# Constants written on the chip, another order of the first loads, and new places of fill products in a dilated-attention encoder on eight cores

**Profile.** How to read it: one execution, slowest core, us unless ns; L and a number is a source line. 1 busy time by engine, 2 the same in 40 slices (tenths; PEclk the granted TensorE clock), 3 DMA queues, 4 the chain that set the end, 5 groups by cost and what they waited for, 6 DMA issues and landing times.

```text
span 1357.9 us, 20764 instructions; the slowest of 8 cores (1353.2 to 1357.9 us)
## 1 busy us (share of the span) xinstructions
PE 1315.8 (97%) x6727; PEld 626.0 (46%) x6727; DVE 1004.2 (74%) x1638; ACT 758.8 (56%) x1269; POOL 96.4 (7%) x154
## 2 busy tenths in 40 slices
PE   4999999899999999999999999999999999999996
PEld 2555654444444444444444444444444444444445
DVE  2766668899687677676678789889777676677688
ACT  2667677897661652733767445543752733733753
POOL 3100001200000000000000000000000000000031
PEclk9999999899999999999999999999999999999999
DMA  9852429660022222223225132360122222223218
GB/s 256 177 145 70 110 56 190 193 170 0 1 47 47 47 41 39 46 47 61 49 78 134 23 63 42 61 163 1 32 47 34 45 47 47 48 36 58 47 32 233
DMA packets 30218, 103.99 MB, mean 77 GB/s; under 512 B 3888, under 2 KB 6304, under 8 KB 26912
## 3 DMA queue, kind: packets, MB, share of 16 engines
q0 software_dynamic: 16928, 58.99, 23.9%
q1 hardware_dynamic: 12496, 43.11, 10.2%
q10 hardware_dynamic: 688, 0.56, 0.1%
HBM read 131.63 MB, written 12.70 MB: 106 GB/s over the span
## 4 chain that ended last, share of the span: by engine, by line
PE 92%; DMA 3%; DVE 2%; issue 1%; ACT 1%; SPq 0%; POOL 0%; DVEq 0%; ACTq 0%; POOLq 0%
PE psum L402 92%; DMA arena<-wv 2%; DVE arena L420 1%; DVE arena L423 1%; DMA arena<-arena 1%; DMA outT<-arena 1%; DMA arena<-scr 0%; ACT arena L415 0%; SPq L436 0%; ACT arena L430 0%; DVE arena L432 0%; POOL arena L436 0%; ACT psum L415 0%; ACT arena L647 0%; DVE psum L420 0%
## 5 line engine op out<-in xcount | busy, mean ns | idle before, releaser
L402 PE MATMUL psum<-arena 128*128 128x512 bf16 (+5 forms) x6727 | 1315.8, 363 | 31.6 <-DMA arena<-cst 13.0
L402 PEld LDWEIGHTS psum<-arena 128*128 128x128 bf16 (+1 forms) x6727 | 626.0, 101 | 721.2 <-issue 78.4
L420 DVE TENSOR_TENSOR arena<-arena,psum 128x512 f32<-128x512 f32 (+2 forms) x340 | 232.0, 696 | 77.2 <-PE psum L402 71.9
L1120 DVE TENSOR_TENSOR arena<-arena 128x512 bf16<-128x512 bf16 (+1 forms) x444 | 222.2, 527 | 16.5 <-DMA arena<-win 4.8
L415 ACT ACTIVATE arena<-psum 128x512 bf16<-128x512 f32 (+2 forms) x284 | 185.5, 668 | 79.5 <-PE psum L402 69.1
L420 DVE TENSOR_TENSOR arena<-arena 128x512 f32<-128x512 f32 (+4 forms) x215 | 182.0, 872 | 29.0 <-ACT arena L415 10.4
L415 ACT ACTIVATE psum<-psum 128x512 f32<-128x512 f32 x144 | 84.0, 584 | 201.4 <-PE psum L402 193.3
L420 DVE TENSOR_TENSOR psum<-arena,psum 128x512 f32<-128x512 f32 x144 | 100.1, 695 | 121.8 <-PE psum L402 120.8
L423 DVE SCALAR_TENSOR_TENSOR arena<-arena 128x512 bf16<-128x512 f32 (+4 forms) x210 | 156.5, 789 | 21.0 <-ACT arena L415 19.6
L430 ACT COPY arena<-psum 128x512 f32<-128x512 f32 (+1 forms) x177 | 105.0, 595 | 118.0 <-PE psum L402 114.2
L430 ACT CAST arena<-psum 128x512 bf16<-128x512 f32 (+2 forms) x132 | 81.3, 620 | 68.6 <-PE psum L402 67.2
(11 more groups left out here) (28 smaller groups left out, 112.2 us busy)
## 6 DMA issues: line engine op xcount, KB each, us to landing
arena<-wup POOLq DMA_DIRECT2D x32, 512.0 KB, 6.3
arena<-wdn POOLq DMA_DIRECT2D x32, 512.0 KB, 6.2
arena<-xT SPq DMA_DIRECT2D x8, 1024.0 KB, 24.6
arena<-arena SPq DMA_DIRECT2D x30, 256.0 KB, 3.7
arena<-scr SPq DMA_DIRECT2D x28, 256.0 KB, 5.3
arena<-xT POOLq DMA_DIRECT2D x6, 1024.0 KB, 12.7
arena<-win POOLq DMA_DIRECT2D x12, 512.0 KB, 6.3
outT<-arena SPq DMA_DIRECT2D x12, 512.0 KB, 6.1
```

The costliest lines, as they stand in the source:

```text
L402: i = e.matmul(o, lhsT=l, rhs=r, start=s0, stop=s1, skip_group_check=True)
L420: return p.op(eng, lambda e: e.tensor_tensor(out=out, in0=in0, in1=in1, op=op), R, W, cost)
L1120: alts = [(e_, lambda e: e.tensor_tensor(out=out[0], in0=a[0], in1=b[0], op=op), c_dve(n, True) if e_ == "dve" else 0.25 + 0.002 * n) for ...
```

**Starting point.**

| | us |
|---|---|
| median of 3 runs | 1359.91 |
| lowest of 3 runs | 1359.69 |
| profiled execution, own time | 1359.46 |
| profiled execution, span of the slowest core | 1357.9 |
| spans of the eight cores | 1353.2 to 1357.9 |
| TensorE busy | 1315.8 (97%) |
| VectorE busy | 1004.2 (74%) |
| ScalarE busy | 758.8 (56%) |
| GpSimd busy | 96.4 (7%) |

**Reference program.**

```python
h = rms_norm(x, g0)                         # layer 0
q, k, v = split(h @ w_qkv)                  # 15 heads of 64, three groups of 5
q, k = rope(rms_norm(q)), rope(rms_norm(k))
# group g: centred window (128, 512, 2048) at dilation (1, 4, 16),
# the groups weighted by their softmax denominators per position and head slot
x = x + concat(o_g * w_g) @ w_o
x = x + relu(rms_norm(x) @ w_up)**2 @ w_down
b, c, u = split(rms_norm(x) @ w_in)         # layer 1
x = x + (b * conv3(c * u)) @ w_out
x = x + relu(rms_norm(x) @ w_up)**2 @ w_down
return rms_norm(x)
```

**Modification.** The two blocks of ones of the constants are written by VectorE instead of being loaded. The small vectors go on the SyncE queue ahead of x, and the first activation-table load no longer waits for them. The first q/k and v weights are issued after the first half tile of x has landed (`xl0[0]`) and not at once, and the next v weights, q/k weights and constants after the sixth half tile (`xl0[5]`, half tiles counted from 0) and not after the third tile (the same transfer as before). The sequence of the fill products, the priorities in the attention stage and constants of the model that orders the work are new. One tile of the last entry of `BY_ACT` (residual added by VectorE instead of being seeded by ScalarE) is taken out.

```diff
-FILL = 'p1 v10 p2 v11 p3 v20 v21 p4 p5 p6 p7'.split()
-AHEAD = [2, 0, 0, 1, 1, 0, 0, 2]
-PRI_P = [-1100, 3500, 4500, 6750, 5800, 2050, 5050, 6250]
-PRI_R = [4750, 3400, 3100, 3600, 1500, 3550, 5150, 5950]
-PRI_V = [0, -3890, 6410]
-PRI_F = {3: 15100, 5: 8100}
+FILL = 'p1 p2 v11 v10 p3 v20 v21 p4 p5 p6 p7'.split()
+AHEAD = [2, 0, 0, 1, 1, 1, 0, 2]
+PRI_P = [-1100, 1750, 5800, 5550, 4000, 5200, 4100, 7350]
+PRI_R = [2150, -50, -100, 5250, 1500, 3250, 6450, 5950]
+PRI_V = [0, -2890, 6210]
+PRI_F = {3: 18800, 5: 9900}
...
-BY_ACT = [[(2, 0), (2, 1), (3, 0), (3, 1)], [], [(2, 1), (1, 0), (3, 1), (3, 0), (2, 0)]]
+BY_ACT = [[(2, 0), (2, 1), (3, 0), (3, 1)], [], [(2, 1), (1, 0), (3, 1), (2, 0)]]
-OPEN = (2, 2)
+OPEN = (5, 5, 5)
+WQ0 = 0
...
-    LAT_PE, LAT_X, DMA_BW = 0.45, 0.2, 320e3
+    LAT_PE, LAT_X, DMA_BW = 0.45, 0.2, 340e3
...
-        free = {e: 0.0 for e in self.ENGS}
+        free = {e: 0.8 for e in self.ENGS}
...
-                rate = self.DMA_BW / len(on)
+                rate = (240e3 if clock < 12 else 310e3 if clock < 25 else self.DMA_BW) / len(on)
...
-        def MMS(mms, R, W, scale=1.0, each=None):
-            cost = cells = 0.0
+        def MMS(mms, R, W, scale=1.0, each=None, base=0.0):
+            cost, cells = base, 0.0
...
         p.pri = -1000
-        xl = [load_x_chunk(tt) for tt in range(4)]
-        DMA("act", sm.ap, sm_d, [], [sm.r()], "sm", 0, 128 * NSM * 4)
-        DMA("pool", cst.ap[:, 0:C_SEL], cst_d[:, 0:C_SEL], [], [cst.r(0, C_SEL)], "cst", 0, 128 * C_SEL * 4)
-        load_wq(0)
-        load_wv(0)
-        ACT(rst[0].ap[:, 0:1], sm.ap[:, S_EPS:S_EPS + 1], AF.Ln, [sm.r()], [rst[0].r(0, 2)], 1, ps=False)
+        for c, v in ((C_ON, 1.0 / 1024.0), (C_O1, 1.0)):
+            p.op("dve", lambda e, a=cst.ap[:, c:c + 128], v=v: e.memset(a, v), [], [cst.r(c, c + 128)], 0.2)
+        DMA("sp", sm.ap, sm_d, [], [sm.r()], "sm", 0, 128 * NSM * 4)
+        xl0 = []
+        for tt in range(4):
+            load_x_chunk(tt)
+        load_wq(0, xl0[WQ0])
+        load_wv(0, xl0[WQ0])
+        ACT(rst[0].ap[:, 0:1], cst.ap[:, C_O1:C_O1 + 1], AF.Ln, [CR1], [rst[0].r(0, 2)], 1, ps=False)
...
-        load_wv(1, xl[OPEN[0]])
-        load_wq(1, xl[OPEN[1]])
+        load_wv(1, xl0[OPEN[0]])
+        load_wq(1, xl0[OPEN[1]])
         DMA("pool", cst.ap[:, C_SEL:NCST], cst_d[:, C_SEL:NCST], [], [cst.r(C_SEL, NCST)], "cst2", 0,
-            128 * (NCST - C_SEL) * 4).deps.add(xl[OPEN[1]])
-        DMA("pool", bd64.ap, bd_d, [], [bd64.r()], "bd", 0, 1 << 16).deps.add(xl[3])
-        load_wv(2, xl[3])
-        load_wq(2, xl[3])
+            128 * (NCST - C_SEL) * 4).deps.add(xl0[OPEN[2]])
+        DMA("pool", bd64.ap, bd_d, [], [bd64.r()], "bd", 0, 1 << 16).deps.add(xl0[7])
+        load_wv(2, xl0[7])
+        load_wq(2, xl0[7])
...
-                ... wr, 0.8 if nl == 2 else 1.0)
+                ... wr, 0.66 if nl == 2 else 1.0)
...
-                    MMS(masks + mms, rd, wr, 1.0 if on_pe else 0.75)
+                    MMS(masks + mms, rd, wr, 1.0, {1: 0.083 if nl == 2 else 0.134, 4: 0.133, 16: 0.131}[D], 0.08 * len(masks))
```

More of the change, by code:

```diff
@@ L593, in load_x_chunk @@
                             "xh%d" % hf, 0, 1 << 20)
+                    xl0.append(d)
                 return d
@@ L788, in out_mms @@
                 MMS(mms, [P.r(), CR1] + [Vb[g].r(sl * 1024 + kt * 64, sl * 1024 + kt * 64 + 64) if nl == 2 else V1[g].r(kt * 128, kt * 128 + 128)
-                                      for (_, kt, _, _, _) in parts for (_, sl, _, _) in lanes], wr, 0.8 if nl == 2 else 1.0)
+                                      for (_, kt, _, _, _) in parts for (_, sl, _, _) in lanes], wr, 0.66 if nl == 2 else 1.0)
                 cur[1] = False
```

**Effect.** About level: a run takes 0.32% more time than it did.

The changed kernel took 1364.61 us (median of 9 runs) against 1360.03 us for the kernel before in the same runs: ratio 1.0032, 95% interval 1.0023 to 1.0041. It is slower by 0.3%, a small but measured loss, and 0.6 us above the range that was given.

A forecast was written before the change was run, and what follows sets the result against it. The prediction took TensorE, busy 1315.8 of 1357.9 us, to bound the kernel. From 1359.9 us it took off 1 us for the start and 4 us for the attention stage, giving 1355 us, between 1347 and 1364.

The forecast's parts named there:

- TensorE is 97% busy, and only its standstills and its clock can change: Whole kernel: TensorE busy 1315.8 of 1357.9 us, no product altered; only places where it idles or runs below full clock shorten.
- The start gains 1 us, since bytes set it and not the order of issue: Start: products move about 2 us forward, but weight transfers at 242 GB/s set the time; 1 us gained, 3 either way.
- New places of the fill products could feed TensorE from 254 to 280 us; I count 4 of 10 us back: Attention stage: 5.5 us idle and about 5 us from the clock; new fill places recover 4 us of the 10.
- The strongest way to the other side: Start and attention stage: weights land some 4 us later, new holes elsewhere cost 5 us more; 1368 us.
- The rest of the program stays near its present order, and the idle time at the end remains: Outside the start and attention stage: order stays near the present one, and 10.8 us idle at the end remain.

**Why the prediction was wrong.**

The prediction was 1355 us, between 1347 and 1364; the change measured 1364.61 us, slower by 0.32% (interval 0.23% to 0.41%).

The main cause of the loss, shown by two runs, lies near 232 us of the attention stage. VectorE's order has a rotary product ahead of the sum of denominators that frees a PSUM bank for TensorE. The product waits for normalisers on a round trip through DRAM, and they are there 7 us later than before (234.0 against 226.9 us), above all because 4 MB of output-projection weights are now issued 1.95 us ahead of its 8 KB write and not 1.7 us behind it. A product directly ahead of such a sum stood in the old order too, but there VectorE waited 0.83 us at it and not 5.67 us. TensorE stood still for 4.88 us (2.9 to 6.5 us over the eight cores), and its granted clock was 0.57 in the 6 us from 234 us, which hold the end of the standstill, and 0.86 in the next 6. With only the rotary product and its twin put behind the sums, the kernel took 1359.07 us (ratio to before 0.9999); with only the weights issued some 30 to 50 us earlier, 1356.95 us (0.9986).

- "TensorE is 97% busy, and only its standstills and its clock can change": right. The products are the same 6727, and the busy time went from 1315.8 to 1318.1 us, which fits the lower granted clock from 204 to 246 us.
- "The start gains 1 us, since bytes set it and not the order of issue": too small. The first product came at 8.6 and not 13.0 us. The q/k weights did land later (21.15 against 19.31 us), but the wait of 2.6 us for the v weights vanished, TensorE was busy 9.5 and not 7.4 of the 10 us from 24 us, and its granted clock there was 1.00 and not 0.83. Up to 68 us TensorE was busy 1.9 us longer in the mean of the cores. In whole times the gain is not separated from noise: with the old start the changed kernel had a ratio of 1.0049 (1.0034 to 1.0065) against 1.0032 (1.0023 to 1.0041) with the new one.
- "New places of the fill products could feed TensorE from 254 to 280 us; I count 4 of 10 us back": this is the step that failed. It read the room for a gain and took a share of it, with no account of which wait ends last there, and the sum put what the new order costs elsewhere at nothing. Nothing came back: TensorE did 20.3 us of products in those 26 us, 20.5 before, and in the mean of the cores the four kernels with the new places were busy 53.5 to 54.1 us from 246 to 306 us, against 53.9 before. And TensorE's busy time fell by 6.6 us between 204 and 246 us on the slowest core, 4.3 us in the mean of the cores, besides the clock. Without the standstill the kernel comes out at 0.9986 to 0.9999 of the old time, so it also misses the forecast 1355 us (0.9964).
- "The strongest way to the other side: weights released later land some 4 us later, and holes as large open elsewhere, 1368 us": half right. A hole of 4.9 us opened elsewhere, but by a late transfer and not by the places alone. The later first weights cost nothing in sum, and with them the time was set too high.
- "The rest of the program stays near its present order, and the idle time at the end remains": nearly. The lag behind the kernel before is 6.3 us at the first load of down-projection weights (379.0 against 372.7 us), and the spans differ by 4.7 us; the stretch behind TensorE's last product is 8.8 us and not 10.7. Over the six kernels it varies from 8.6 to 10.8 us, and no run was made to find out why.

Left open: why the old places with the new start took 1369.66 us. There the order of the stage was found anew, and TensorE's 15.5 us of waits for VectorE and ScalarE from 204 to 306 us come in small pieces. Of these, 4.1 us stand behind the same late round trip, by the trace alone; no piece was tried by a run. Open too is which of the new values (sequence of the fill, priorities, modelled costs) brought the weights ahead of the write; they were always changed together.

The Trainium skill bears on both halves of the cause. In "DMA: Bandwidth & Descriptors", section "Issuing engines are not separate DMA queues", it says that transfers from different issuing engines run on the same 16 DMA engines and interleave. The trace agrees: with the loads from GpSimd's queue just ahead, the four reads from SyncE's queue took 10.5 us (median), and 4.7 us with the loads issued 30 to 50 us earlier. In "DVE: scalar operands, raw-bit mode, write accounting and state across instructions", section "Flops that outlive an instruction", it says that VectorE's queue is one in-order queue. The trace agrees: a sum of 1.04 us, which has no need of the product, stood behind one that waited 5.67 us.

**What to carry to other kernels.**

In an order fixed ahead of time, look on each engine for an instruction that waits for a transfer and has behind it the one that frees a bank of a busier engine; put the waiting one behind, or the transfer earlier. Here a small round trip through DRAM was slow when large loads had been issued just ahead of it (write to read 5.1 to 6.9 us over the eight cores, against 2.7 to 3.2 us with the loads moved away), so loads that are not needed soon belong into a quiet stretch. And a change of places or costs in such a scheduler is a draw of a new order for the whole stage: ask where it will stand still, not how much idle time there is to win.

**What was not expected of the hardware.**

In the kernel before, an 8 KB write to DRAM let its reader be issued 2.1 us later on all eight cores; it went out 0.2 to 2.7 us ahead of 4 MB of loads. In the changed kernel it went out 1.95 to 2.3 us behind the first of them, and the reader followed 5.1 to 6.9 us later. With the old kernel and the new start, which splits the pair, the write ahead took 1.9 to 3.3 us and the one behind 7.6 to 9.5 us.

The granted clock was 0.57 in the 6 us from 234 us, in which a standstill of 4.88 us ended: most of that time ran at 1.2 and not 2.4 GHz. That makes the standstill dearer than its length, by an estimate from the two stretches some 2.4 us of work (0.43 of 3.55 us busy and 0.14 of 5.94 us).
